# Sorting a mixture of experts' gathers by slot, and adding the last expert's rows by matmul

**Profile.** One profiled execution on the slowest core, in us unless ns is written; L12 is line 12 of the kernel. 1 busy time (PEld: TensorE's weight loads), 2 busy tenths in 40 slices (PEclk: granted clock), 3 DMA queues, 4 the chain that ended last, 5 costly groups with the idle time before them and its releaser, 6 DMA issues.

```text
span 1957.5 us, 24937 instructions
## 1 busy us (share of the span) xinstructions
PE 1904.2 (97%) x9070; PEld 1261.3 (64%) x9070; DVE 1100.5 (56%) x2047; ACT 471.6 (24%) x1016; POOL 400.4 (20%) x310
## 2 busy tenths in 40 slices
PE   9999999999999999999999999999999999999994
PEld 5655658766665546888665556586666655468882
DVE  4778732633787866111567785436348788641116
ACT  3133313343321011111132333133332300111112
POOL 2322233122220012000424222421222200210014
PEclk9999999999999999999999999999999999999997
DMA  4554677422328406999832111122223392179996
GB/s 180 205 218 191 230 273 267 186 87 92 126 88 324 159 25 228 407 396 370 329 131 105 75 76 76 44 87 82 86 86 119 129 358 81 70 275 423 386 372 247
DMA packets 77913, 376.30 MB, mean 192 GB/s; under 512 B 6705, under 2 KB 15281, under 8 KB 64578
## 3 DMA queue, kind: packets, MB, share of 16 engines
q1 hardware_dynamic: 43154, 260.35, 34.4%
q10 hardware_dynamic: 26000, 82.90, 11.0%
q0 software_dynamic: 8640, 31.46, 4.2%
HBM read 262.44 MB, written 113.30 MB: 192 GB/s over the span
## 4 chain that ended last, share of the span: by engine, by line
PE 90%; DVE 5%; DMA 3%; ACT 1%; issue 1%; POOL 0%; ACTq 0%; DVEq 0%; SPq 0%; POOLq 0%
PE bank L1083 41%; PE bank L2252 10%; PE bank L2111 8%; PE bank L2136 6%; PE bank L2287 4%; PE bank L1096 3%; PE bank L1109 2%; PE bank L1137 2%; PE bank L795 2%; PE bank L1151 1%; PE bank L2244 1%; PE bank L1286 1%; PE bank L1168 1%; PE bank L778 1%; PE bank L2261 1%
## 5 line engine op out<-in xcount | busy, mean ns | idle before, releaser
L1083 PE MATMUL bank<-x,ring 128*128 128x384 f32 x1056 | 357.9, 489 | 2.3 <-issue 2.3
L1083 PE MATMUL bank<-hT,ring 128*128 128x384 f32 x1056 | 357.8, 489 | 0.2
L1083 PEld LDWEIGHTS bank<-hT,ring 128*128 128x128 f32 x1056 | 196.3, 190 | 136.4 <-issue 11.0
L1083 PEld LDWEIGHTS bank<-x,ring 128*128 128x128 f32 x1056 | 195.8, 190 | 135.6 <-issue 10.8
L1592 DVE SCALAR_TENSOR_TENSOR reg_a<-cvx,pp,reg_a 128x783 f32<-128x783 f32 x120 | 136.3, 1136 | 4.3
L1535 DVE SCALAR_TENSOR_TENSOR gbuf<-bank,sums 128x384 f32<-128x384 f32 x96 | 53.5, 557 | 136.8 <-PE bank L1083 131.2
L1350 ACT ACTIVATE sums<-bank 128x384 f32<-128x384 f32 x132 | 64.7, 490 | 255.5 <-PE bank L1083 248.5
L2650 DVE SCALAR_TENSOR_TENSOR prob<-prob,bank 128x256 f32<-128x256 f32 x30 | 12.6, 421 | 181.4 <-ACT prob L2367 181.3
L1882 POOL TENSOR_TENSOR ring<-dg,ring 128x512 f32<-128x512 f32 x24 | 33.2, 1385 | 250.8 <-PE bank L1083 250.8
L1856 POOL TENSOR_TENSOR ring<-ring 128x512 f32<-128x512 f32 x44 | 64.0, 1454 | 95.0 <-PE bank L1083 70.6
L2335 ACT ACTIVATE prob<-x 128x1024 f32<-128x1024 f32 x12 | 12.7, 1057 | 291.7 <-DVE x L2500 291.7
(11 more groups left out here) (392 smaller groups left out, 3238.2 us busy)
## 6 DMA issues: line engine op xcount, KB each, us to landing
ring<-in_wd SPq DMA_DIRECT2D x26, 2048.0 KB, 8.8
blocks<-hT SPq DMA_DIRECT2D x16, 3072.0 KB, 22.1
gate_dram<-gbuf ACTq DMA_DIRECT2D x64, 384.0 KB, 2.3
ring<-gate_dram SPq DMA_DIRECT2D x16, 1536.0 KB, 7.3
ring<-in_we SPq DMA_DIRECT2D x8, 2048.0 KB, 14.7
hT<-blocks ACTq DMA_DIRECT2D x26, 512.0 KB, 9.6
wide<-in_we SPq DMA_DIRECT2D x6, 2048.0 KB, 24.3
oT<-in_we SPq DMA_DIRECT2D x6, 2048.0 KB, 22.5
```

The source lines that it names most:

```text
L1083: mm = nc.tensor.matmul(bank[i % 2][:, 0:HALF], w[:, k, :], a[:, k, :], start=(k == 0 and r in (0, 1, 3)), stop=(k == 3), skip_group_check ...
```

**Timings so far.**

| | before |
|---|---|
| median of 3 executions | 1958.54 us |
| the profiled execution's own time | 1959.32 us |
| its span | 1957.5 us |
| TensorE matmul busy | 1904.2 us (97%) |
| VectorE busy | 1100.5 us (56%) |
| ScalarE busy | 471.6 us (24%) |
| GpSimd busy | 400.4 us (20%) |
| chain that ended last: PE, DVE, DMA | 90%, 5%, 3% |

**Computes.**

```python
for l in range(2):
    x = x + hybrid_mixer(rms_norm(x, norm_mix_g[l]), ...)
    h = rms_norm(x, norm_ffn_g[l])
    g_idx = argmax(h @ w_group + b_group)           # 1 of 4 groups
    top_val, top_idx = top_k(e_logits[g_idx], 2)    # 2 of its 4 experts
    x = x + sum over both experts e of weight_e * ((silu(h @ w1[e]) * (h @ w3[e])) @ w2[e])
return rms_norm(x, final_norm_g)
```

**Change tried.** A token's two slots are sorted. The lower one, which never lies with the last four experts, is gathered after the loop (one gather to a tile); the higher one is gathered when all experts but END are stored, and the separate buffer is gone. END's result stays in SBUF. For every tile a 128x128 matrix holds a token's weight where its higher slot lies in END's block; it is turned on TensorE, and its product with END's rows is added to x by VectorE from PSUM, two halves to a tile. The down product of position 14 moves ahead of END's up product. The sixteen filler products are gone. The core of the diff:

```diff
-        w_top = [rt[:, 144 + T * c:144 + T * (c + 1)] for c in range(TOP)]
-
-        w_late = rt[:, 320:320 + T]
+        w_first, w_second = rt[:, 320:320 + T], rt[:, 320 + T:320 + 2 * T]
         flat_of = lambda a: a.rearrange("p a b -> p (a b)")
-        back_place = [(ring[:, 0, 2 * D:3 * D], ring[:, 0, 3 * D:4 * D]), (flat_of(cvx[:, :, :])[:, 0:D], flat_of(gbuf[:, :, :])[:, 0:D]),
-                      (flat_of(dg[:, :, :]), reg_a[:, D:2 * D]), (wide[:, 0:D], wide[:, D:2 * D]),
-                      (wide[:, 2 * D:3 * D], wide[:, 3 * D:4 * D])]
-        back_place += [back_place[1]]
-
-        def y_late(t):
+        first_place = [ring[:, 0, 2 * D:3 * D], ring[:, 0, 3 * D:4 * D], flat_of(cvx[:, :, :])[:, 0:D], flat_of(gbuf[:, :, :])[:, 0:D],
+                       reg_a[:, D:2 * D], flat_of(dg[:, :, :])]
+
+        def second_place(t):
             return reg_b[:, t * D:(t + 1) * D]
 
-        def gather(pool, layer, t):
-            if t >= 3:
-                pool.wait_ge(combined, TOP * (T * layer + t - 2))
-            for c in range(TOP):
-                i = TOP * t + c
-                pool.indirect_dma_start(
-                    out=back_place[t][c], out_offset=None, in_=blocks,
-                    in_offset=bass.IndirectOffsetOnAxis(ap=slots[:, i:i + 1], axis=0)).then_inc(gathered[t], 16)
+        y_end = flat_of(cvx[:, :, :])[:, 0:D]
+        end_rows = am_rows[:, :].rearrange("p (t c) -> p t c", t=T)
+        end_turned = flat_of(sums[:, :, :]).rearrange("p (t c) -> p t c", t=T)
+
+        def end_bank(layer, t):
+            return (bank[4:6], bank[6:8], bank[0:2], bank[2:4])[t % (2 if layer < L else 4)]
+
+        def add_end(pe, layer, t):
+
+            if t >= 4 or (t >= 2 and layer < L):
+                pe.wait_ge(x_new, t - 1 if layer < L else t - 3)
+            for c in range(2):
+                mm = nc.tensor.matmul(end_bank(layer, t)[c][:, :], end_turned[:, t, :], y_end[:, c * 512:(c + 1) * 512],
+                                      start=True, stop=True)
+            mm.then_inc(end_mm, 1)
+
+        def gather_first(pool, layer, t):
+            pool.indirect_dma_start(
+                out=first_place[t], out_offset=None, in_=blocks,
+                in_offset=bass.IndirectOffsetOnAxis(ap=first_slots[:, t:t + 1], axis=0)).then_inc(gathered[t], 16)
 
         def combine(dve, layer, t):
-            dve.wait_ge(gathered[t], 16 * ((TOP + 1) * layer + TOP))
-            for c in range(TOP):
-                stt(x[:, t, :], back_place[t][c], w_top[c][:, t:t + 1], x[:, t, :], ALU.mult, ALU.add
-                    ).then_inc(combined, 1)
-                dve.wait_ge(combined, TOP * (T * layer + t) + c + 1)
-
-        def gather_late(pool, layer, t):
+            dve.wait_ge(gathered[t], 16 * (TOP * layer + 1))
+            stt(x[:, t, :], first_place[t], w_first[:, t:t + 1], x[:, t, :], ALU.mult, ALU.add).then_inc(combined, 1)
+            dve.wait_ge(combined, TOP * T * layer + t + 1)
+
+        def combine_second(dve, layer, t):
+            dve.wait_ge(gathered[t], 16 * TOP * (layer + 1))
+            stt(x[:, t, :], second_place(t), w_second[:, t:t + 1], x[:, t, :], ALU.mult, ALU.add).then_inc(combined, 1)
...
+        def gather_second(pool, layer, t):
 
             if t == 0:
-                pool.wait_ge(late_out, 16 * LATE * layer)
-                pool.wait_ge(combined, TOP * T * layer)
+                pool.wait_ge(late_out, 16 * (LATE - 1) * layer)
+                pool.wait_ge(combined, TOP * T * (layer - 1) + T)
...
+            if layer:
+                add_end(pe, layer, 2)
+                add_end(pe, layer, 3)
             turn(0)
             for first in AT_PAIRS:
                 tile(first - 1)
+                if layer and first == AT_PAIRS[0]:
+                    add_end(pe, layer, 4)
                 turn(first + 1)
+                if layer and first == AT_PAIRS[0]:
+                    add_end(pe, layer, 5)
...
-            def add_late(t):
-                dve.wait_ge(gathered[t], 16 * (TOP + 1) * layer)
-                done(stt(x[:, t, :], y_late(t), w_late[:, t:t + 1], x[:, t, :], ALU.mult, ALU.add), x_new)
+            def add_last(t):
+                dve.wait_ge(end_mm, T * (layer - 1) + t + 1)
+                for c in range(2):
+                    xs = x[:, t, c * 512:(c + 1) * 512]
+                    done(tt(xs, end_bank(layer, t)[c][:, :], xs, ALU.add), x_new if c else None)
+
+            def second(t):
+                combine_second(dve, layer - 1, t)
...
                 if layer and t + 2 < T:
-                    add_late(t + 2)
+                    second(t + 2)
+                    add_last(t + 2)
 
             if layer == L:
-                for t in range(3):
-                    if t == 2:
-                        variance(0)
-                    add_late(t)
+                second(1)
+                add_last(0)
+                second(2)
+                add_last(1)
+                variance(0)
+                second(3)
                 for t in range(T):
-                    if t + 1 < T:
-                        variance(t + 1)
+                    if t:
+                        variance(t)
                     scale(t)
-                    if t + 3 < T:
-                        add_late(t + 3)
+                    if t + 2 < T:
+                        add_last(t + 2)
+                    if t + 4 < T:
+                        second(t + 4)
                 return
             if layer:
-                for n in range(4):
+                second(0)
+                add_last(0)
+                second(1)
+                add_last(1)
+                variance(0)
+                weights_sum(0)
+                scale(0)
+                for n in range(1, 4):
                     weights_sum(n)
-                add_late(0)
-                variance(0)
-                scale(0)
-                add_late(1)
-                add_late(2)
+                second(2)
+                add_last(2)
...
-            for t in range(T - 1):
-                gather_late(pool, layer, t)
+            for t in range(T):
+                gather_second(pool, layer, t)
             pool.wait_ge(cleared, layer)
             pool.sem_inc(entered, 1)
...
             y_sb = [flat[:, (4 + s) * D:(5 + s) * D] for s in range(2)]
+            y_at = lambda b: y_end if b == END else y_sb[b % 2]
...
+                elif b == END:
+                    eng.wait_ge(combined, TOP * T * layer + 3)
                 elif b > LOOP + 2:
-                    eng.wait_ge(late_out, 16 * LATE * layer + 32)
+                    eng.wait_ge(late_out, 16 * (LATE - 1) * layer + 32)
...
                 up(LOOP + 1)
-                for b in range(LOOP + 1, NE):
-                    if b + 1 < NE:
-                        up(b + 1)
-                    if b + 2 < NE:
-                        turn_in(b + 2)
+                for b in range(LOOP + 1, END - 1):
+                    up(b + 1)
+                    turn_in(b + 2)
                     down(b)
+                down(END - 1)
+                up(END)
+
+                pe.wait_ge(table_done, 3)
+                for t in range(T):
+                    mm = nc.tensor.transpose(bank[2 + t // 4][:, (t % 4) * P:(t % 4 + 1) * P], end_rows[:, t, :], ident)
+                mm.then_inc(xt_mm, 1)
+                down(END)
+                pe.wait_ge(y_ev, pos(END) + 1)
+                pe.wait_ge(y_ev_act, pos(END) + 1)
+                pe.wait_ge(xt_ev, pos(END) + 3)
...
+                    if b == END:
+                        return
                     act.wait_ge(y_ev, pos(b) + 1)
                     act.wait_ge(y_ev_act, pos(b) + 1)
-                    if b < LOOP:
-                        act.dma_start(block_rows[PER_EXPERT * ORDER[b]], y_sb[s]).then_inc(y_out[s], 16)
-                    else:
-                        n = b - LOOP - 1
-                        act.dma_start(late_dram[n * P:(n + 1) * P, :], y_sb[s]).then_inc(late_out, 16)
+                    act.dma_start(block_rows[PER_EXPERT * ORDER[b]], y_sb[s]).then_inc(y_out[s] if b < LOOP else late_out, 16)
...
+                    if t == T - 1:
                         pool.wait_ge(xt_mm, pos(LOOP + 2) + 1)
-                    if t == 3:
-                        pool.wait_ge(up_mm, pos(LOOP + 1) + 1)
                         pool.sem_inc(layer_over, 1)
-                    gather(pool, layer, t)
+                    gather_first(pool, layer, t)
...
+                def by_order():
+
+                    one, two = slot_f[:, :, 0], slot_f[:, :, 1]
+                    done(tt(slot_order[:, 0, :], one, two, ALU.min))
+                    done(tt(slot_order[:, 1, :], one, two, ALU.max))
+                    done(nc.vector.tensor_copy(first_slots[:, :], slot_order[:, 0, :]))
+                    done(nc.vector.tensor_copy(second_slots[:, :], slot_order[:, 1, :]), table_done)
+                    done(tt(in_order[:, 0, :], one, two, ALU.is_lt))
```

(123 more changed lines are left out.)

**Effect.** Run time stayed within half a per cent, up by 0.36%.

| | before | after |
|---|---|---|
| median of 6 executions each | 1959.45 us | 1966.28 us |
| lowest to highest | 1958.09 to 1960.26 us | 1965.80 to 1968.03 us |
| ratio to the kernel before | | 1.0036, 95% interval 1.0026 to 1.0046 |
| profiled span | 1957.5 us | 1965.1 us |

The account below looks back on a forecast made before the run. The prediction took VectorE's work on the experts' rows to bound both places; 1958.5 us plus 5 us at the end and 2.5 us between the layers gave 1966 us, range 1960.5 to 1970.

Parts of the forecast that it names:

- END's store and gather leave the path, and VectorE starts about 5.5 us earlier: At the end: with store and gather off the path, VectorE starts near 1931.5, 5.5 us earlier, despite a 1.3 us wait.
- At the end, 24.5 us of work and 3.4 us of waits for GpSimd, against 16.5: 5 us lost: Final norm: VectorE has 24.5 us of work instead of 16.5, five scales wait 3.4 us; it ends 5 us later.
- Between the layers, VectorE takes some 22 us to the third norm, and the pair products come 2.5 us later: Second layer's head: adds, weight sums and norms take VectorE some 22 us; pair products move to about 991, 2.5 us later.
- TensorE is full behind that, so the delay stays: Second layer, behind the first pair products: TensorE is full, so the 2.5 us delay stays.
- The fillers only covered idle time: Between the layers: the removed filler products only covered idle time; no size was given.
- What the moved down product brings: Both places: no size of its own; the 5.5 us earlier start was forecast as a whole.
- The sum, 1958.5 + 5 + 2.5 = 1966 us: Whole kernel: 1958.5 us plus 5 us at the end and 2.5 us between the layers, 1966 us.

**Why the prediction was right, and where it was thin.**

The main cause of the 6.8 us: behind each layer's last expert the path runs through VectorE, and the change gave VectorE more work than its earlier start is worth. At the end it started adding 5.79 us earlier, then took 28.21 us instead of 17.37. In the second layer's head it started 6.5 us earlier, then took 25.08 us to the first pair product instead of 15.38. With the first half of each tile's PSUM add left out, and every product of TensorE kept, the kernel took 1959.76 us, 6.5 us less and about the time before.

- *END's store and gather leave the path, and VectorE starts about 5.5 us earlier.* At the end it did, by 5.79 us. END's down product waited 0.81 us for its hidden rows, behind the six turns of the weight matrices; 1.3 us had been forecast.
- *At the end, 24.5 us of work and 3.4 us of waits for GpSimd, against 16.5: 5 us lost.* The stretch grew by 5.05 us. A pair of PSUM adds took 1.42 us, and five scales waited 3.3 us. With the variance moved ahead of the next add, that stretch fell by 3.01 us, so these waits were a loss of the order chosen and not of the idea. The first scale's wait for GpSimd, 0.5 us, and the first PSUM add's for TensorE, 0.4 us, had not been counted; VectorE's work was 24.0 us, 0.5 less than forecast, so the size came out right by small errors that cancelled. The 16.5 us for the kernel before were a misreading: VectorE was said to work without a break, but it took 17.37 us there, 1.0 of it waits (0.58, 0.21 and 0.25 us). The forecast end time was counted from the measured end, so this did not enter the sum.
- *Between the layers, VectorE takes some 22 us to the third norm, and the pair products come 2.5 us later.* It was 22.4 us (966.46 to 988.83), but the loss was 3.20 us by that stretch, 0.7 more than forecast. This term was sized too low: the first scale's wait, 0.52 us, was not in it, and the experts had come 0.34 us earlier, so on the timeline itself the pair products moved by 2.86 us. The first tile was turned 2.85 us earlier on the timeline; 2 had been forecast.
- *TensorE is full behind that, so the delay stays.* Of 2.86 us at the first pair product 2.63 were still there at the last experts of layer 2 (1900.91 against 1898.28).
- *The fillers only covered idle time.* For the time of the changed kernel this held: the granted clock stayed 1.00 through the head. The step said nothing of the clock, though, and there it was thin. With half of the end products left out TensorE waited 2.03 us at a time there, its granted clock fell to 0.50, and six products took 8.12 us instead of 5.39. With the down product put back and every end product kept, TensorE waited 3.05 us, and the clock was 0.65 behind that. Both waits are longer than any that TensorE has in the changed kernel's head (1.43 us). That the end products took over from the fillers in keeping the clock up is argued and not shown, since no kernel was run with neither of them. The Trainium skill, page "TensorE: Matmul & The Clock Gate", section "What's actually happening", says that the throttled clock is the default and activity releases it; the run with half of the end products agrees, with 0.50 where the work had thinned out.
- *What the moved down product brings* was not priced by itself: it was one with the earlier start. With the down product of position 14 put back behind END's up product the kernel took 1972.74 us. The move hides that expert's store and the second gather behind END's up product; without it the change would have lost 13 us against the kernel before.
- *The sum, 1958.5 + 5 + 2.5 = 1966 us.* That it met 1966.28 us so closely is in part luck: the kernel before measured 1959.45 us, 0.9 above the base of the sum, and the loss was 6.8 us by the medians (7.6 by the profiled spans) where 7.5 had been forecast.

**What to carry to other kernels.**

Taking a transfer off the path is worth about the wait that it ended (here 5.36 us of idle VectorE at the end, and it started 5.79 us earlier); count what the engine behind it must then do, operation by operation, before the saving is booked. Work that filled the old wait (here four weight sums, 5 us) comes back onto the path when the wait goes. A value that makes a round trip over another engine (here 0.66 us to a tile) wants an operation of other data between its request and its use.

**What the hardware showed beside that.**

In the changed kernel GpSimd's power of one column took 1.54 us in the final norm while VectorE ran a gathered add, 1.48 us in the second layer's head while VectorE ran a weight sum, and 0.55 us in the other rows of both places. With the variance moved ahead of the next add it took 0.55 us also while VectorE added from PSUM (from the timeline of that run):

```profile
1942.37 1.27 DVE L694 SCALAR_TENSOR_TENSOR x<-reg_b,small,x 128x1024 f32<-128x1024 f32 x1
...
1942.54 1.54 POOL L1041 TENSOR_TENSOR small<-small 128x1 f32<-128x1 f32 x1 [7.98 <-DVE small L922]
...
1945.56 1.41 DVE L915 TENSOR_TENSOR x<-bank,x 128x512 f32<-128x512 f32 x2
1945.72 0.55 POOL L1041 TENSOR_TENSOR small<-small 128x1 f32<-128x1 f32 x1 [1.64 <-DVE small L922]
```

The Trainium skill, "GPSIMD Engine Reference", section "1. Specifications", has GpSimd's SBUF interfaces shared with VectorE, in contention where a VectorE instruction has two inputs in SBUF; these rows agree: the gathered add and the weight sum have two, the PSUM add one.

And the clock: in the profiled executions of two kernels with the same code in the routing of the first layer (TensorE busy 8.10 and 8.12 of 10 us between 760 and 770) it was granted at 1.00 in one and fell to a mean of 0.78 from 770 to 780 in the other, which lost 3.0 us there. A difference of that size between kernels has to be looked for in the stretch that was changed, not in the whole time alone.
